# A decoder block's front: order of the first loads, size of the shift-and-scale step, lead of the transposes

**Profile.** How to read it: one execution, slowest core, us unless ns; L and a number is a source line. 1 busy time by engine, 2 the same in 40 slices (tenths; PEclk the granted TensorE clock), 3 DMA queues, 4 the chain that set the end, 5 groups by cost and what they waited for, 6 DMA issues and landing times.

```text
span 1147.9 us, 18822 instructions; the slowest of 8 cores (1141.5 to 1147.9 us)
## 1 busy us (share of the span) xinstructions
PE 1011.3 (88%) x6538; PEld 585.0 (51%) x6538; DVE 600.5 (52%) x1115; ACT 405.3 (35%) x692; POOL 254.8 (22%) x337
## 2 busy tenths in 40 slices
PE   0179988888876799999999899999999999999996
PEld 0144555555634354554444434444598744444885
DVE  6443776753585435445677653443454344444345
ACT  0366554456567556552233221111111022222012
POOL 2111584685551225321001010000000000001000
PEclk9999999899998899999999999999999999999999
DMA  8992355420130011608000654446432044547702
GB/s 260 277 243 49 118 154 161 127 71 12 25 55 1 11 20 18 103 1 204 35 1 1 174 98 75 79 81 120 94 59 52 1 111 92 110 106 133 129 38 111
DMA packets 23960, 103.55 MB, mean 90 GB/s; under 512 B 2839, under 2 KB 3900, under 8 KB 19388
## 3 DMA queue, kind: packets, MB, share of 16 engines
q0 software_dynamic: 8688, 49.81, 25.0%
q1 hardware_dynamic: 15180, 52.54, 14.2%
HBM read 142.18 MB, written 8.39 MB: 131 GB/s over the span
## 4 chain that ended last, share of the span: by engine, by line
PE 74%; DMA 6%; DVE 6%; issue 5%; ACT 4%; POOL 3%; SPq 1%; DVEq 0%; POOLq 0%; ACTq 0%
PE ps L979 13%; PE ps L965 13%; PE ps L969 13%; PE ps L894 5%; PE ps L861 4%; PE ps L921 4%; PE ps L802 4%; PE ps L828 3%; DMA mem<-w_adaT 3%; DMA mem<-x 3%; PE ps L868 2%; PE ps L750 2%; PE ps L899 2%; PE ps L834 2%; PE ps L776 2%
## 5 line engine op out<-in xcount | busy, mean ns | idle before, releaser
L1162 DVE SCALAR_TENSOR_TENSOR mem<-mem,ps 128x512 f32<-128x512 f32 (+1 forms) x224 | 154.0, 688 | 208.5 <-ACT mem L1142 147.1
L965 PE MATMUL ps<-mem 128*128 128x512 bf16 x704 | 166.3, 379 | 2.5 <-DVE mem L1165 2.5
L969 PE MATMUL ps<-mem 128*128 128x512 bf16 x704 | 166.3, 379 | 0.0
L979 PE MATMUL ps<-mem 128*128 128x256 bf16 x1408 | 155.3, 273 | 2.1 <-DVE mem L1162 2.1
L1038 ACT ACTIVATE mem<-ps 128x1024 bf16<-128x1024 f32 x112 | 113.9, 1024 | 103.0 <-PE ps L778 102.1
L1142 ACT ACTIVATE mem<-ps 128x512 f32<-128x512 f32 x88 | 52.6, 598 | 276.0 <-PE ps L965 276.0
L979 PEld LDWEIGHTS ps<-mem 128*128 128x128 bf16 x1408 | 137.3, 98 | 18.8 <-issue 3.0
L567 POOL TENSOR_TENSOR mem<-mem 128x1 f32<-128x1 f32 (+2 forms) x81 | 58.4, 721 | 316.3 <-DVE mem L1159 309.1
L965 PEld LDWEIGHTS ps<-mem 128*128 128x128 bf16 x704 | 68.7, 98 | 86.1 <-issue 3.7
L969 PEld LDWEIGHTS ps<-mem 128*128 128x128 bf16 x704 | 68.9, 98 | 83.1
L1165 DVE TENSOR_TENSOR mem<-mem 128x512 bf16<-128x512 bf16 (+5 forms) x194 | 96.4, 511 | 27.9 <-ACT mem L1041 11.8
(11 more groups left out here) (105 smaller groups left out, 1204.9 us busy)
## 6 DMA issues: line engine op xcount, KB each, us to landing
mem<-w_adaT SPq DMA_DIRECT2D x48, 512.0 KB, 4.3
mem<-w_ffn_in POOLq DMA_DIRECT2D x22, 1024.0 KB, 8.3
mem<-x SPq DMA_DIRECT2D x32, 512.0 KB, 13.5
mem<-w_ffn_out POOLq DMA_DIRECT2D x8, 1408.0 KB, 15.6
out<-mem SPq DMA_DIRECT2D x16, 512.0 KB, 2.8
mem<-w_gate POOLq DMA_DIRECT2D x16, 256.0 KB, 9.9
mem<-w_qk POOLq DMA_DIRECT2D x4, 512.0 KB, 9.2
mem<-w_glu POOLq DMA_DIRECT2D x1, 2048.0 KB, 23.2
```

The source lines that it names most:

```text
L965: i = e.matmul(bank(b), lhsT=w[:, kc, fi * 128:(fi + 1) * 128], rhs=H2[:, kc, tcx * 512:(tcx + 1) * 512], start=(kc == 0), stop=(kc == 7))
L969: i = e.matmul(bank(b + 1), lhsT=w[:, kc, 256 + fi * 128:384 + fi * 128], rhs=H2[:, kc, tcx * 512:(tcx + 1) * 512], start=(kc == 0), stop= ...
L979: i = e.matmul(bank(fo % 6)[:, 0:256], lhsT=ACTT[:, f, t * 128:(t + 1) * 128], rhs=WO[WO_AT[4 * hf + nq]][:, f, :], start=(f == 0), stop=( ...
L1162: return v.inc(e.scalar_tensor_tensor(out=out, in0=in0, scalar=sc, in1=in1, op0=op0, op1=op1), done)
```

**Timings so far.**

| | us |
|---|---|
| time, median of 3 runs | 1148.82 |
| the profiled execution, its time | 1149.65 |
| the profiled execution, span of its slowest core (core 6) | 1147.9 |
| spans of the eight cores | 1141.5 to 1147.9 |
| last ada chunk in VectorE, start | 51.55 |
| first value matmul, start | 62.86 |
| last q and k matmuls of the front, end | 114.10 |

**Task.**

```python
ada = silu(c) @ w_ada + b_ada                 # 6 x 1024: shift, scale, gate for each half
h = rmsnorm(x, norm1_g) * (1 + sc1) + sh1
q, k, v, glu, gates = split(h @ w_in)          # 512, 512, 512, 1024, 2048 columns
a = diff_attention(q, k, v, lam, rel_bias)     # 4 heads, causal, with a T5 bias table
cv = causal depthwise convolution branch of glu
x = x + gt1 * ((sigmoid(g_attn) * a@w_o + sigmoid(g_conv) * cv) @ w_out)
h2 = rmsnorm(x, norm2_g) * (1 + sc2) + sh2
x = x + gt2 * ((silu(h2 @ w_g) * (h2 @ w_u)) @ w_ffn_out)
out = rmsnorm(x, final_g)
```

**Modification.** Two x tiles instead of four are loaded ahead of the last ada chunk. The write of the bias table and its reading back are issued by ScalarE, not in the queue of the x loads, which then runs through without a wait for the table. Shift and scale is done for two tiles at a time. The transposes run two tiles ahead at first and three later, instead of four; squares run four tiles ahead of the values instead of six, and copies two to three instead of four. Two weight loads on GpSimd are issued later.

```diff
--- before.py
+++ after.py
@@ -505,15 +505,9 @@
                     e.dma_start(out=oh_sb, in_=oh_d).then_inc(d_tab, 16)
                     e.dma_start(out=rbaug[0:32, :], in_=rb_d).then_inc(d_tab, 16)
                     e.dma_start(out=ch4, in_=bass.AP(rb_d.tensor, 124, [[1, 4], [1, 1]])).then_inc(d_tab, 16)
-                if j >= 11:
-                    x_load(j - 11)
-            q.wait_ge(v_t4, 1)
-            e.dma_start(out=scr_d, in_=t4).then_inc(d_scr, 16)
-            for t in range(5, 8):
-                x_load(t)
-            q.wait_ge(d_scr, 16)
-            e.dma_start(out=hank, in_=bass.AP(scr_d.tensor, 0, [[1, 128], [384, 4], [1, 256]])).then_inc(d_hank, 16)
-            for t in range(8, NT):
+                if j >= 13:
+                    x_load(j - 13)
+            for t in range(3, NT):
                 x_load(t)
             e.dma_start(out=CBB, in_=bass.AP(cb_d.tensor, 0, [[0, 128], [1, 512]])).then_inc(d_cbb, 16)
             for j in range(32):
@@ -584,9 +578,9 @@
                 norm1(t)
                 if t == 0:
                     qk_load(0)
-                if t == 7:
+                if t == 10:
                     e.dma_start(out=WGLU, in_=tile(wglu_d, 0, 8)).then_inc(d_wglu, 16)
-                if t == 11:
+                if t == 13:
                     qk_load(1)
 
             g.wait_ge(v_xs1, NT)
@@ -740,9 +734,11 @@
 
             def front(t, q_and_k):
 
-                if t + 4 < NT:
-                    transposes1(t + 4)
-                pe.wait_ge(v_ht, t // 4 + 1)
+                if t < 3:
+                    transposes1(t + 2)
+                if 2 <= t < NT - 3:
+                    transposes1(t + 3)
+                pe.wait_ge(v_ht, t // 2 + 1)
                 pe.wait_ge(d_wv, 16)
                 if t >= 4:
                     pe.wait_ge(a_v, t - 3)
@@ -922,7 +918,7 @@
                                      start=(kc == 0), stop=(kc == 7))
                     pe.inc(i, p_x1)
 
-            for t in range(4):
+            for t in range(2):
                 transposes1(t)
             for t in range(NT):
                 front(t, piece)
@@ -1001,20 +997,26 @@
                        a_cp1)
 
             sq = []
-            for t in range(4):
-                square1(t)
+            a_.wait_ge(v_t4, 1)
+            e.dma_start(out=scr_d, in_=t4).then_inc(d_scr, 16)
             a_.wait_ge(v_lamt, 1)
             a_.inc(e.activation(out=lams[:, 2:4], in_=lams[:, 0:2], func=AF.Exp), a_lam)
-            for t in range(4):
-                copy1(t)
-                if t < 2:
-                    square1(4 + t)
+            square1(0)
+            a_.wait_ge(d_scr, 16)
+            e.dma_start(out=hank, in_=bass.AP(scr_d.tensor, 0, [[1, 128], [384, 4], [1, 256]])).then_inc(d_hank, 16)
+            square1(1)
+            copy1(0)
+            copy1(1)
+            square1(2)
+            square1(3)
 
             def values1(t, evict):
-                if t + 6 < NT:
-                    square1(t + 6)
+                if t < 3:
+                    copy1(t + 2)
                 if t + 4 < NT:
-                    copy1(t + 4)
+                    square1(t + 4)
+                if 2 <= t < NT - 3:
+                    copy1(t + 3)
                 if t == 0:
                     a_.wait_ge(g_z, 3)
                 if t == 3:
@@ -1197,9 +1199,9 @@
                 ts(XS1[t % 3], XR[t], rsA[:, t:t + 1], None, ALU.mult, done=v_xs1)
 
             def norm_affine(q):
-                v.wait_ge(a_cp1, 4 * q + 4)
+                v.wait_ge(a_cp1, 2 * q + 2)
                 for kc in range(8):
-                    sl = HT[:, kc, q * 512:(q + 1) * 512]
+                    sl = HT[:, kc, q * 256:(q + 1) * 256]
                     ts(sl, sl, A1[:, kc:kc + 1], S1[:, kc:kc + 1], ALU.mult, ALU.add, done=(v_ht if kc == 7 else None))
 
             for j in range(6):
@@ -1213,22 +1215,26 @@
             v.inc(e.reduce_sum(out=lams[:, 0:2], in_=LAMT, axis=AX.X), v_lamt)
             v.wait_ge(p_tab, 1)
             ts(t4[:, 0:383], bank(6)[0:4, 0:383], ch4[:, 0:1], None, ALU.subtract, done=v_t4)
-            for j in range(6, 12):
+            for j in range(6, 14):
                 ada(j)
             norm_tv(0)
-            for j in range(12, 16):
-                ada(j)
-                norm_xs(j - 12)
-                if j < 15:
-                    norm_tv(j - 11)
+            ada(14)
+            norm_xs(0)
+            norm_tv(1)
+            norm_xs(1)
+            ada(15)
             v.own()
             tt(CADA[:, 0:16], CADA[:, 0:16], PK[:, PK_BADA:PK_BADA + 16], ALU.add)
             v.own()
             stt(A1, CADA[:, 8:16], 1.0, PK[:, PK_N1:PK_N1 + 8], ALU.add, ALU.mult)
             cp(S1, CADA[:, 0:8])
-            norm_tv(4)
+            norm_tv(2)
             v.own()
             norm_affine(0)
+            norm_xs(2)
+            norm_tv(3)
+            norm_xs(3)
+            norm_tv(4)
             v.wait_ge(a_lam, 1)
             tt(lams[:, 4:5], lams[:, 3:4], lams[:, 2:3], ALU.subtract)
             v.own()
@@ -1333,10 +1339,11 @@
                 norm_xs(t)
                 if t + 1 < NT:
                     norm_tv(t + 1)
+                if t % 2 == 0:
+                    norm_affine(t // 2 - 1)
                 if t % 4 == 0 and t > 4:
-                    norm_affine(t // 4 - 1)
                     evict("q", 0, t // 4 - 2)
-            norm_affine(3)
+            norm_affine(7)
             for t in range(2, 4):
                 evict("q", 0, t)
             for s_ in range(len(PLAN)):
```

**Predicted.** The front was taken as bound first by the DMA engines, then by TensorE. Minus 7 us (opening) plus 7.7 (steady part) gave about +0.7 us on 1148.8, so 1149.5 us, range 1143 to 1154.

**Effect.** Change in run time: +0.43%.

| | before | after |
|---|---|---|
| time, median (3 and 5 runs), us | 1148.82 | 1153.81 |
| ratio to before, 95% interval | | 1.0043 [1.0033, 1.0054] |
| the profiled execution, its time | 1149.65 | 1155.41 |
| span of its slowest core | 1147.9 (core 6) | 1153.8 (core 3) |
| first value matmul, mean of the 8 cores | 63.75 | 53.99 |

What follows compares the result with a forecast made beforehand.

Steps and rivals of the forecast that it cites:

- an earlier start given back by a shorter lead: Front of the kernel, called the likeliest case: no change in time, within 2% at chance 0.98.
- Both terms of its sum: Front: minus 7 us from the opening, plus 7.7 us lost in the steady part, about +0.7 us together.
- The earlier start: Opening: first value matmuls near 56 us against 62.86, 6 to 8 us earlier, with the last ada chunk at about 49.5.
- Pairs with the q and k pieces hide it: Steady part of the front: pairs of tiles with q and k work hide the 6.8 us chain, so lose nothing.
- The chain from one pair to the next: Steady part: eviction, square, mean, shift and scale, norm, handovers, transposes, matmuls take 6.8 us, where TensorE has 4.35 of work.
- The first four tiles: Steady part, tiles 0 to 4: roughly 2.8 us lost to the chain between pairs.
- The later tiles: Steady part: 2 us lost in tiles 4 to 8, 3 in 8 to 12 and none after.
- All behind the front moves along: Everything behind the first 114 us of 1148 should move with the front, unchanged.

**Why the prediction was right about the kind and short by 4 us.**

The prediction said 1149.5 us in a range of 1143 to 1154 and no change beyond 2%; measured were 1153.81 us, at the range's upper end. Its mechanism, an earlier start given back by a shorter lead, is what happened. Both terms of its sum were too small: 7 us gained where it was 9.8, and 7.7 lost where it was 13.2. The two errors have opposite signs and partly cancel in the sum; that the time still fell inside the range, by 0.2 us, is luck to that extent.

**The main cause.** With the change TensorE starts its values 9.8 us earlier and then takes 13.2 us more from there to the first scores (65.5 against 52.2 us, mean of the cores). What costs it is a lead of three tiles in an order of the queues that was made for four: the values of tile t stand in TensorE's queue behind the transposes of tile t+3, and these wait for a norm on VectorE whose square ScalarE has only just made. TensorE waited for such a norm five times between the first values and the scores, 10.3 us in all, where the kernel before, with transposes four tiles ahead in the same order, had no such wait. With the values put ahead of those transposes (and the copies and the shift and scale moved to match), and loads, sizes and lead as changed, the five waits were gone, 6.8 of the 13.2 us came back, and the kernel took 1147.2 us; with the move on VectorE alone it took 1152.3 on the same chip, where the kernel before took 1149.0. The other 6.4 us go with four waits, 6.2 us in all, in which values wait for their own shift and scale; for tiles 6 and 10 it stands on VectorE behind the norm of a tile two further on, whose square ScalarE starts behind an eviction of k; for tiles 2 and 14 it waits for a copy that ScalarE makes behind an eviction of values. That is read from the trace, and no run takes these waits away.

**The earlier start: right, sized too small.** Forecast were 6 to 8 us; measured 7.7 us on the slowest cores of the two profiles (62.86 to 55.17) and 9.8 us in the mean. It was expected that the bias table's 512 KB, moved to a second queue, would hold the last ada chunk back by 2 us, to 49.5. The table's reading took 18.4 us from issue to landing, and VectorE took up the last chunk at 47.48, right behind the norm of tile 1, without a wait. From that chunk to the first values 6.6 us were forecast and 7.7 measured (11.7 before, mean of the cores), so the smaller first step gained 4.0 us. The other 5.8 are the last chunk, taken up at 46.3 instead of 52.1. With the old order of loads put back it was taken up at 48.5: 2.2 us belong to the order of the loads, and the cause of the other 3.6 stays open. What is seen is that before, seven of the eight cores waited 0.8 to 3.5 us for this chunk to land, and with the old loads put back none did.

**"Pairs with the q and k pieces hide it": right.** From the values of tile 6 to those of tile 8, with the q and k pieces between them, TensorE had no idle time (84.77 to 92.57). The loss of every four tiles is made in the pair before, from tile 4's values to tile 6's. A wait of 1.67 us ahead of tile 5's values lies in that pair: ScalarE evicts k (76.41) before it makes the square of tile 8 (76.89), whose mean (78.14), norm (79.15) and transposes (80.16) stand ahead of tile 5's values, though their input was ready. By these rows it is no loss beside that of the pair, since tile 6's values wait for a chain that runs past it, over the eviction of tile 4's values.

**The chain from one pair to the next: right in kind, 1.4 us too short. This is the step that was mis-sized.** It was put at 6.8 us; from tile 4's values to tile 6's it took 8.17 (76.60 to 84.77), where the kernel before took 4.34. Three terms were missing or too small. VectorE evicts q, 0.6 us, between shift and scale and the norm that TensorE waits for. ScalarE evicts tile 4's values 0.5 us late, at 78.83, with a square and a copy ahead of it in its queue. And mean and shift and scale took 2.2 us, not 1.85: eight operations of 256 columns took 2.14, not 1.6. The eight operations of 512 columns took 2.67 us, so halving the columns took off 0.066 us of 0.334 each, and 0.2 us of an operation do not depend on its size. The Trainium skill, page "VectorE: DVE Perf Modes", section "The TRN2 errata — SBUF-src ops pay a fixed extra latency per instruction", says that such operations carry a fixed cost each, so that small operands pay the most; this trace agrees, by the 0.2 us. That price was mostly hidden: put alone into the kernel before, the halves cost 0.9 us between first values and scores.

**The first four tiles: 2.8 us forecast, 5.3 measured (16.51 to 21.78).** Of the 2.5 us that the forecast lacked, 1.6 are the clock. The wait of 3.29 us ahead of tile 5's transposes left TensorE idle from 60.9 to 64.2 us, the granted clock behind it was 0.51, and the values of tile 2 took 3.46 us instead of 1.89. In the kernel before no such stretch followed the first values; with the order moved the gap was 1.4 us, and the clock stayed at 1.00. The Trainium skill, page "TensorE: Matmul & The Clock Gate", section "Part 1: The HAM clock gate", gives 1.2 and 2.4 GHz as the two levels and idleness as what leads to the lower one; the trace agrees, with 3.46 beside 1.89 us for the same eight matmuls.

**The later tiles: 2 and 3 us forecast, 3.3 and 4.3 measured**, by the chain's missing terms above. From tile 12 on nothing was forecast and 0.35 us measured.

**All behind the front moves along: right.** The scores started 3.5 us later and the last matmul came 3.4 us later, in the mean of the cores.

**The old lead does not fit the early start.** Putting back the old lead of squares, copies and transposes, with the early start kept, left the time at 1154.4 us. Tiles 4 to 12 got 4.4 of their 7.6 us back, so there the shorter lead does cost about what was forecast of it (2 and 3 us), but tiles 0 to 4 lost 3.7 more, since the squares then waited for x tiles still under way and the copies stood behind them. The smaller operations alone, in the kernel before, cost 0.9 us from first values to scores; its time rose by more (ratio 1.0037 [1.0013, 1.0061]) than the 1.7 us by which its scores were late, and that stays open.

**What to carry to other kernels.**

When a lead is shortened, write down for each engine what now stands in its queue ahead of the bottleneck's next piece, and follow that item back through every engine: here the values' input was ready, and work for three tiles later stood in front of them. Put into the sum of the chain what the helper engines do between its links: here an eviction of q on VectorE (0.6 us) and a square and a copy ahead of an eviction on ScalarE (0.5 us). An earlier start is worth what the steady part behind it can take up, and the gap of 3.3 us on TensorE was paid twice here, once as idle time and once as matmuls at the lower clock; gaps of 1.4 to 1.8 us were paid once.

**What was not expected of the hardware.**

The 0.5 MB read of the bias table, issued from a second queue while the 16 DMA engines were fully in use (share 1.01), took 18.4 us to land, against 8.3 us in the queue of the x loads; VectorE took up the last ada chunk beside it without a wait; whether x tiles landed later for it, no run separates. All eight cores show the lower clock after the gap in the changed kernel: the values of tile 2 took 3.01 to 3.46 us on them. On seven the granted clock from 64 to 69 us was 0.66 to 0.68; on the eighth (core 7) the gap ended 3 us earlier, at 60.95, and its clock was 0.66 from 60 to 65 us.
